# Streaming encoder layer on eight cores: four pieces of work moved within a steady iteration

### What does this kernel compute?

```python
def trunk_layer(x, ...):                      # d_model 1024, DeepNorm alpha = 2**0.25
    mix = token_mixers(x, ...)
    h = layer_norm(ALPHA * x + mix, ln1_g, ln1_b)
    return layer_norm(ALPHA * h + swiglu(h, w_gate, w_up, w_down), ln2_g, ln2_b)

def token_mixers(x, ...):
    z, xbc, dt_raw, q, k, v = split(x @ w_in)
    xbc = silu(conv_b + sum(conv_w[i] * shifted(xbc, i) for i in range(4)))
    xs, B, C = split(xbc)                      # 8 heads x 64, 2 groups of 128 states
    dt = softplus(dt_raw + dt_bias)
    y = ssd_scan(xs, dt, -exp(a_log), B, C, state) + d_skip * xs
    y = gated_rms_norm(y, z, ssm_norm_w)
    o = band_attention(q, k, v, slopes, sinks) # 8 query heads, 2 KV heads, window 128
    return concat(y, o) @ w_out
```

### What was edited?

The last projection (`x`, 3) now stands behind all the norms and transposes spread between the projections. The first score stage stands ahead of `dta` and `dtb` (the decay preparation), so also ahead of the first down unit. The last down unit stands behind the four `xt`. In stage `fa` VectorE forms the masked product of C and B (`cbm`) first instead of third; ScalarE's copy of B (`Btok`) waits for that product alone instead of for it and two more.

```diff
-            ORDER += interleave(proj, side, 1) if proj else side
+
+            ORDER += interleave(proj[:-1], side, 1) + proj[-1:] if proj else side
...
-                main = [("dta", t, 0), ("dtb", t, 0)] + sum(ms[:-1], [])
+                main = sum(ms[:-1], [])
+                first = main.pop([item[0] for item in main].index("sc"))
+                main = [first, ("dta", t, 0), ("dtb", t, 0)] + main
...
-                ORDER += interleave(queue, xts) if queue else xts
+                ORDER += interleave(queue[:-1], xts) + queue[-1:] if len(queue) > 1 else xts + queue
...
                 elif st == "fa":
-                    e.wait_ge(*ev_part(("fa", t, i), 1))
+                    e.wait_ge(*ev_part(("fa", t, i), 2))
...
                     px = bank(k).bitcast(BF16)[:, 0:512]
+                    e.tensor_tensor(out=cbm[par][:], in0=bank(k + 1)[:, 256:512].rearrange("p (g l) -> p g l", g=2),
+                                    in1=tri_f.unsqueeze(1).broadcast_to([128, 2, 128]),
+                                    op=ALU.mult).then_inc(EV[("fa", t, i)][0], 1)
                     if gb > 1:
                         e.wait_ge(pe_ya, gb - 1)
...
-                    e.tensor_tensor(out=cbm[par][:], in0=bank(k + 1)[:, 256:512].rearrange("p (g l) -> p g l", g=2),
-                                    in1=tri_f.unsqueeze(1).broadcast_to([128, 2, 128]),
-                                    op=ALU.mult).then_inc(EV[("fa", t, i)][0], 1)
```

### Where does the old version spend its time?

How to read it: one execution, slowest core, us unless ns; L and a number is a source line. 1 busy time by engine, 2 the same in 40 slices (tenths; PEclk the granted TensorE clock), 3 DMA queues, 4 the chain that set the end, 5 groups by cost and what they waited for, 6 DMA issues and landing times.

```text
span 1839.3 us, 31979 instructions; the slowest of 8 cores (1833.2 to 1839.3 us)
## 1 busy us (share of the span) xinstructions
PE 1584.0 (86%) x11048; PEld 960.6 (52%) x11048; DVE 947.7 (52%) x1502; ACT 596.6 (32%) x937; POOL 489.1 (27%) x517
## 2 busy tenths in 40 slices
PE   5546469989999999989998899999998999987991
PEld 4323335567545664466545654566446654564470
DVE  1467116474475746475556637574647545573111
ACT  2334212342433442333323342334233333333101
POOL 2301005000560127001810154013700181016305
PEclk9868779999999999999999999999999999998996
DMA  9999994632557235633554355723562255323431
GB/s 195 196 124 147 125 173 128 177 75 67 172 167 187 62 120 174 200 84 96 173 185 113 86 158 167 186 67 115 172 195 81 94 170 162 121 73 125 155 111 46
DMA packets 68373, 249.40 MB, mean 136 GB/s; under 512 B 8310, under 2 KB 8566, under 8 KB 67484
## 3 DMA queue, kind: packets, MB, share of 16 engines
q1 hardware_dynamic: 55232, 196.86, 35.5%
q0 software_dynamic: 12688, 49.96, 16.3%
q10 hardware_dynamic: 300, 0.55, 0.1%
HBM read 257.49 MB, written 39.87 MB: 162 GB/s over the span
## 4 chain that ended last, share of the span: by engine, by line
PE 79%; DVE 10%; issue 5%; another core or an unknown queue 2%; POOL 2%; DMA 1%; ACT 1%; DVEq 0%; POOLq 0%; ACTq 0%
PE bank L801 33%; PE bank L830 14%; PE bank L630 10%; PE bank L771 6%; PE bank L620 3%; PE bank L780 1%; DVE sb_F L1111 1%; DVE sb_gn L1223 1%; DVE sb_l_st L1046 1%; DMA sb_hT<-x 1%; PE bank L599 1%; PE bank L690 1%; DVE sb_F L1187 1%; PE bank L642 1%
## 5 line engine op out<-in xcount | busy, mean ns | idle before, releaser
L801 PE MATMUL bank<-sb_hT,sb_slot 128*128 128x512 bf16 x2816 | 612.6, 380 | 10.6 <-DVE sb_hT L1254 10.6
L801 PEld LDWEIGHTS bank<-sb_hT,sb_slot 128*128 128x128 bf16 x2816 | 274.8, 98 | 341.9 <-issue 14.7
L830 PE MATMUL bank<-sb_slot,sb_act 128*128 128x256 bf16 x2816 | 334.3, 277 | 12.1 <-DVE sb_act L1274 10.2
L830 PEld LDWEIGHTS bank<-sb_slot,sb_act 128*128 128x128 bf16 x2816 | 275.8, 99 | 58.1 <-issue 19.3
L1274 DVE TENSOR_TENSOR sb_act<-sb_sgf,bank 128x512 bf16<-128x512 f32 x176 | 118.8, 684 | 284.9 <-PE bank L801 278.7
L1012 ACT ACTIVATE sb_sgf<-bank 128x512 f32<-128x512 f32 x176 | 105.1, 597 | 416.6 <-PE bank L801 384.3
L1111 DVE SCALAR_TENSOR_TENSOR sb_F<-sb_pre,sb_cf,sb_F 128x512 f32<-128x512 bf16 x192 | 226.7, 1184 | 18.7 <-ACT sb_F L919 5.3
L630 PE MATMUL bank<-sb_xT,sb_slot 128*128 128x512 bf16 x768 | 177.3, 386 | 13.0 <-DMA sb_slot<-wscr 13.0
L471 POOL TENSOR_TENSOR sb_hb<-sb_hb,sb_cf 128x1024 f32<-128x1024 f32 x64 | 159.5, 2492 | 6.5 <-ACT sb_hb L1023 5.9
L473 POOL TENSOR_TENSOR sb_hb<-sb_hb,sb_cf 128x1024 f32<-128x1024 f32 x64 | 157.2, 2456 | 9.5 <-POOL sb_hb L471 0.4
L524 POOL TENSOR_SCALAR sb_rms<-sb_rss 128x2 f32<-128x2 f32 x33 | 6.3, 191 | 566.3 <-ACT sb_gn L984 566.3
(11 more groups left out here) (209 smaller groups left out, 1763.6 us busy)
## 6 DMA issues: line engine op xcount, KB each, us to landing
sb_slot<-wscr SPq DMA_DIRECT2D x303, 512.0 KB, 4.4
sb_hb<-x SPq DMA_DIRECT2D x32, 512.0 KB, 9.0
y<-sb_hb POOLq DMA_DIRECT2D x32, 512.0 KB, 4.2
wscr<-wp POOLq DMA_DIRECT2D x30, 512.0 KB, 120.9
sb_slot<-wscr SPq DMA_DIRECT2D x32, 384.0 KB, 5.3
sb_hT<-x POOLq DMA_DIRECT2D x32, 256.0 KB, 9.0
sb_slot<-wp POOLq DMA_DIRECT2D x9, 512.0 KB, 21.0
wscr<-sb_slot SPq DMA_DIRECT2D x9, 512.0 KB, 11.9
```

Of the source, the lines that this page charges most:

```text
L801: m = e.matmul(pt, sl[:, kc, cols(jj)], hT[:, kc, :], start=kc == 0, stop=kc == 7)
L830: m = e.matmul(pt[:, 0:256], act_b[:, f, cols(b)], w_, start=f == 0, stop=f == 21)
```

### How fast was the old version?

| | us |
|---|---|
| time, median of 3 (lowest to highest) | 1840.68 (1840.05 to 1841.87) |
| the profiled execution: its time / its span | 1840.35 / 1839.3 |
| spans of the eight cores | 1833.2 to 1839.3 |
| TensorE busy | 1584.0 (86%) |
| VectorE busy | 947.7 (52%) |
| ScalarE busy | 596.6 (32%) |
| GpSimd busy | 489.1 (27%) |
| 347 matmuls of 512 columns in a row, inside `gu` | 75.06 |
| TensorE busy in 899 to 975 / 975 to 1000 / 1000 to 1050 / 1055.7 to 1096.4 | 75.70 / 21.27 / 44.93 / 39.17 |
| VectorE busy in the same stretches | 43.55 / 15.94 / 36.80 / 16.57 |
| one exponential of a score stage on ScalarE (L950) | 1.02 |

### Faster or slower?

New time over old: 0.9962, so close to no change.

The changed kernel takes 1838.19 us (median of 17 runs) against 1841.91 us for the kernel before (17 runs): ratio 0.9962, 95% interval 0.9947 to 0.9978. Both medians are over all 17 runs, while the ratio leaves out those in which a die ran slow (5 of the 17 of the changed kernel) and stands for some 7 us. It is faster, by a third of the 20 us that were forecast, and outside the range.

A forecast was written before the change was run, and what follows sets the result against it. TensorE was taken to bound the steady iteration, idling only in short waits between stages. Savings of 9, 6, 3.5 and 4.5 us summed to 23 us, less 3 us for gate output waits: 1821 us, range 1811 to 1832.

The forecast's parts named there:

- the first scores: Four matmuls of 0.22 us, placed in the 1.43 us ahead of the first down unit: save 3.5 of 10.2 us.
- the last down unit: 2.56 us of work on TensorE, to cover the eviction of the transposed x, 7.0 us in 6 waits: save 6 us.
- the last projection: 16 matmuls run while the last transposes are evicted, covering the first gate product's wait, 10.6 us in 7 iterations: save 9 us.
- B's copy: Made early, so VectorE's last product frees the pair the state product waits for: about 0.6 us, eight times, 4.5 us.
- mostly fits: The scores' exponential, 1.02 us, delays the decay preparation, ready at 976.9 and wanted by TensorE at 978.5, so little is lost.
- give a little back: Four transposes in a row over three pairs of banks return a little of the 7.0 us, leaving 6 us.
- The 3 us taken off for the normalised gate output: Part of the 23 us returns as longer waits for this output, 43.1 us already, which VectorE paces: 3 us off.
- The forecast's way to slower: VectorE's chain, pushed back 1 to 2 us per iteration, paces the mixers and crowded transposes stall: 1846 us; slower 0.03.

### Why the prediction missed: right mechanisms, one queue overlooked

Forecast were 1821 us (1811 to 1832), 20 us less than before; measured were 1838.19 against 1841.91 us, and 10.7 us of gain in the median core (the mean over runs of the median of the eight cores' spans, each kernel against the one before it on the same chip).

In waits of TensorE, 23 us were to go and 10.2 us went: 7.3 us are missing at the first scores, 4.8 at the last down unit, 0.7 at the last projection and 0.3 at B's copy, and the normalised gate output gave 0.3.

**Main cause: the scores' place in ScalarE's queue.** The forecast said that the scores' exponential, 1.02 us, "mostly fits" ahead of the decay preparation, because dtA, the decay that VectorE forms from it, was ready at 976.9 us and TensorE wanted it at 978.5, a slack of 1.6 us. This step failed. What moved was not one exponential but everything ahead of it in a queue that runs in order: ScalarE now stands 1.40 us until TensorE has the scores, then loads the exponential's table (1.28 us, which before began 0.02 us behind the last activation of the gate products' stretch), then runs the exponential. dtA came 1.40 + 0.9 us later, counted from the last gate product, 0.7 us more than the slack. That made a wait of 0.8 to 0.9 us in four iterations, and of 1.6 us in the three where the scores themselves wait for a bank: 8.3 us of new waits, against 4.5 us that the early scores saved (3.5 forecast). With the decay preparation put back ahead of the scores, and TensorE's order left alone, those seven waits vanished and the kernel took 1816.85 us, ratio 0.9884 (0.9867 to 0.9900), 19.9 us of gain in the median core. That is 9.2 us more than the changed kernel's 10.7. With the scores moved alone the kernel was slower, 1843.16 us, ratio 1.0029. The Trainium skill, on its page "ScalarE: Activation LUTs", section "What ACT_TABLE_LOAD costs", gives a load 1283 ns; the trace agrees with 1.28 us. It adds 1380 ns of drain for each switch, which this trace doesn't show: in the kernel with the decay preparation put back the load began 0.02 us after the activation ahead of it had ended, and the next activation began 0.01 us after the load.

**The last down unit was mis-sized.** It was to bring 6 us, 1 us less than the waits it covers, since four transposes in a row over three pairs of banks "give a little back". They give back nearly all: the fourth transpose stands 0.88 us in five iterations and the first z product, which follows, 1.4 us in two, 5.8 us for 7.0. Moved alone it made the kernel slower, 1840.15 us, ratio 1.0012. Two things were missing. Three transposes take 1.5 us together, but the first pair is free only after its own transpose and a copy of 1.0 us, 0.2 us later. And TensorE then still has six semaphore waits to pass, which takes 0.67 us and which no work hides there, since the first of them is the wait for the pair.

**The last projection was right in its waits.** The projection moved behind the transposes was to save 9 us, and 8.3 went, with the one short wait at a bank that it still holds (0.9 us), as foreseen; of the seven waits counted on, the last (1.4 us) stands in an iteration without a projection and stayed. Moved alone, though, it shortened the cores by 2.7 us only and left the time as it was (ratio 1.0003), and TensorE fell to the half clock, 1.2 GHz, more often at a later pause: 6.5 such spells a core instead of 3.75, each costing some 1.67 us. Over eight cores, 45 spells stand by the pause of 1.9 us ahead of the state product, against 22 before. In the changed kernel, where the early copy of B cuts that pause to 1.4 us, it is 13, and there are 3.75 spells a core again. That the shorter pause is why the 8.3 us arrive there is likely but not shown, since B's copy wasn't tried alone.

**B's copy was right.** ScalarE's copy of B, made early, was to save 4.5 us; 4.2 us of waits went (1.9 us each became 1.4), now ended by VectorE's last product instead of the copy. It wasn't tried alone.

**The 3 us taken off for the normalised gate output were not needed.** That wait was 43.1 us before, 42.8 after and 42.9 in the fastest kernel. VectorE followed TensorE's earlier starts, so it swallowed no savings. The forecast's way to slower, in which VectorE's chain paces the mixers, falls with it.

**And the measure itself.** The time is the slowest core's. In the first measurement 7 of the 12 runs behind the ratio had two to four cores 4 to 16 us behind at a lower clock, in the traced one 0.81 against 1.00 while the first gate products ran. That is why the median moved by so much less than the typical core. On another chip the same kernel took 1829.4 us against 1841.1, ratio 0.9943. What brings such lag isn't settled. With the projection left in its old place ahead of the first gate products it came once in three runs; the changed kernel beside them had one core 4 us behind, once in four. Over all such runs whose clocks are on record, some core's mean clock was 0.943 or below in 10 of 31 with the last projection moved, and in 1 of 49 without, which points to that move.

The waits of the moves, taken with their signs, add up to -10.2 us, close to the median core's 10.7. Three of the moves tried singly (last projection, first scores, last down unit) measured -2.7, +6.1 and +1.8 us, and with 4.2 us for the fourth they would make +1.0, not -10.7. The single kernels have 6.5, 5.4 and 5.1 half-clock spells a core between 320 and 1630 us against 3.75 both before and after (4.9 in the kernel with the decay preparation put back, where one a core stands by a pause of 3.9 us that in the others falls behind 1630 us), 5.75 spells more in all, at 1.67 us 9.6 us of the 11.7 us between the two sums. That the spells are the reason is argued from these counts, not isolated.

### What carries over to other kernels?

When a stage is moved in an order that all engines walk, price it on each engine's queue: what stands behind it there waits not only for its own duration but for its input to arrive, and for a table load that it takes over, as here. A filler for one engine should be placed at its own spot in each queue, here scores early on TensorE and behind the decay preparation on ScalarE; in this kernel that was worth 9.2 us. And count the buffers of a ring before packing its users together: four transposes in a row over three pairs of banks stalled 0.88 us here, of which 0.2 us was the eviction and 0.67 us the semaphore waits that a busy TensorE hides.

### What did the runs show of the hardware?

Between 320 and 1630 us the granted clock fell to 1.2 GHz at or just behind pauses of 1.4 to 2.5 us in the mixers (and one of 3.9 us), but not at each, and cost 1.67 us where it was read: with 0.54 us and 1.94 us of idle, 0.7 us of work between them, the next down unit took 4.23 us in one kernel, and 2.56 us in the kernel before behind the same two pauses. With the last projection moved alone, spells by that pause rose from 22 to 45 over eight cores, though the pause itself was the same. So removing one pause can go with more spells at another; why, no run here shows. Besides, two of a die's four cores had a granted clock of 0.81 for some 45 us, from about 270 us on, while the other two had 1.00. The Trainium skill, on its page "TensorE: Matmul & The Clock Gate", section "Seeing it yourself", tells of a peak-current limit that "takes the whole die" to 81.2%; the level is that of the trace, but here it held two cores of the die and not the others.
